# Two kinds of feed-forward pass made one, and the memory products moved into the mixer

### What does this kernel compute?

```python
def swiglu(x, w_gate, w_up, w_down):
    return (jax.nn.silu(x @ w_gate) * (x @ w_up)) @ w_down

def memory_cross_attention(u, m, w_cq, w_ck, w_cv, w_co):
    B, S, _ = u.shape
    M = m.shape[1]                                   # 256
    q = (u @ w_cq).reshape(B, S, 4, 512)
    k = (m @ w_ck).reshape(B, M, 4, 512)
    v = (m @ w_cv).reshape(B, M, 4, 512)
    s = jnp.einsum('bshc,bmhc->bhsm', q, k) * (512 ** -0.5)
    p = jax.nn.softmax(s, axis=-1)
    o = jnp.einsum('bhsm,bmhc->bshc', p, v).reshape(B, S, 2048)
    return o @ w_co

h = x                                                # (4, 2048, 2048) f32
h = h + 0.5 * swiglu(rmsnorm(h, g1), w1_gate, w1_up, w1_down)    # hidden width 5632
h = h + hybrid_mixer(rmsnorm(h, g_mix), positions, w_in, pool_w, pool_scale, w_out)
h = h + memory_cross_attention(rmsnorm(h, g_cross), rmsnorm(mem, g_mem), w_cq, w_ck, w_cv, w_co)
h = h + 0.5 * swiglu(rmsnorm(h, g2), w2_gate, w2_up, w2_down)
out = rmsnorm(h, g_final)
```

### What was edited?

All three passes now use one routine. Their first group (4 blocks) is plain and works on tokens that are multiplied by the gain but not by the norm (in `XB`); the norm factor goes onto the products. The scaled tokens for the block sums (in `XA`) and the sums themselves are made meanwhile. The other 40 blocks take seven products for eight in gate and up, and four of the five remaining groups do so in the down product, as passes 0 and 2 did before. The 64 memory units go into the mixer's list by a table of shares, with their input prepared at the end of pass 1 and kept in scratch memory, and with copies out through two buffers of half the size, by ScalarE. The pool output takes the way through scratch memory as well. The position tables are made in 4 chunks in pass 0 and 4 in pass 1, each with twice the distinct angles, three steps to a pair instead of twelve. Several multiplications by the gain move from VectorE to ScalarE.

```diff
-def ffn_order(gi):
-
-    fs = list(range(gi * G, gi * G + G))
-    if gi == 0:
-        for hf in range(2):
-            for f in fs[:2]:
-                yield ('gate', f, hf)
-                yield ('up', f, hf)
-        fs = fs[2:]
-    for f in fs:
-        for part in ('gate', 'up'):
-            for hf in range(2):
-                yield (part, f, hf)
...
+def open_units(p):
+
+    if p == 1:
+        return [(part, f, hf) for f in range(4) for part in ('gate', 'up') for hf in range(2)]
+    return [(part, f, hf) for f0 in (0, 2) for hf in range(2) for f in (f0, f0 + 1) for part in ('gate', 'up')]
+
+
+def norm_steps(hf):
+    return [('stat', hf), ('root', hf), ('inv', hf)]
 
 
 def scales(hf, ks):
     return [('scale', hf, k) for k in ks]
 
 
-def squares(hf, ks):
-    return [('sq', hf, k) for k in ks]
-
-
-def block_sums():
+def open_steps(p):
+
+    units = open_units(p)
+    plain = [('g',) + u for u in units]
+    post = [('post',) + u for u in units]
+    if p == 0:
+        yield from [('in', 0, k) for k in range(KC)]
+        yield plain[0]
+        yield from norm_steps(0)
+        yield from scales(0, range(4))
+        for i in range(4):
+            yield plain[1 + i]
+            yield from [('in', 1, 4 * i + k) for k in range(2)]
+            yield post[i]
+            yield from [('in', 1, 4 * i + 2 + k) for k in range(2)]
+        yield from norm_steps(1)
+        held = scales(0, range(4, KC)) + scales(1, range(KC))
+        yield from weave([st for i in range(5, 16) for st in (plain[i], post[i - 1])] + [post[15]], held)
+    elif p == 1:
+        yield from plain[:3]
+        yield from norm_steps(0)
+        yield plain[3]
+        yield from norm_steps(1)
+        held = scales(0, range(KC)) + scales(1, range(KC))
+        yield from weave([st for i in range(4, 16) for st in (post[i - 4], plain[i])] + post[12:], held)
+    else:
+        yield from plain[:2]
+        yield from norm_steps(1)
+        held = scales(1, range(KC))
+        yield from weave([st for i in range(2, 16) for st in (post[i - 2], plain[i])] + post[14:], held)
+
+
+def first_sums():
 
     steps = []
     for n in range(4):
-        steps += scales(1, (2 * n, 2 * n + 1)) + scales(1, (8 + 2 * n, 9 + 2 * n)) + [('t', 1, n), ('t', 2, n)]
+        steps += [('t', 1, n), ('t', 2, n)]
+    steps += sums(2, 1)
+    steps += [('t', 3, n) for n in range(4)] + sums(2, 2) + [('t', 4, n) for n in range(4)]
     return steps
...
-    if gi == 0:
-        head = opening(0) + second(0)
-        firsts = [st for st in head if st[0] == 'm']
-        if p == 0:
-            yield from squares(0, range(16)) + [('root', 0), ('inv', 0)] + scales(0, range(16)) + sums(0, 1, 2, 3, 4)
-            for i, st in enumerate(firsts):
-                yield st
-                yield from squares(1, range(4 * i, 4 * i + 4))
-                if i < 2:
-                    yield ('snap',) + st[1:]
-            yield from [('root', 1), ('inv', 1)] + block_sums()
-            yield from [st for st in head if st[0] in ('add', 'silu', 'mul')]
-            yield from opening(1) + second(1)
-        else:
-            yield from sums(0, 1, 2) + opening(0) + [('stat', 1), ('root', 1), ('inv', 1)]
-            yield from firsts[2:] + block_sums()
-            yield from [st for st in second(0) if st[0] in ('add', 'silu', 'mul')] + sums(0, 3, 4)
-        yield from turns_of(3) + turns_of(4)
-        yield from others(0)
-        q = 1
-        if p == 0:
-            yield from [('sum', 1, 'up', 1), ('sum', 2, 'up', 1)] + sums(1, 3, 4)
-            yield from others(1)
-            q = 2
     for n in range(q, last):
         steps = opening(n)
-        if n > 2 and n == q and seven(gi - 1):
+        if n == q and seven(gi - 1):
             steps.append(('sum', 1, 'gate', n))
         if n > 2:
-            steps.append(('sum', 2, 'gate', n))
-        steps += [('sum', 1, 'up', n), ('sum', 2, 'up', n)] + (sums(n, 3, 4) if n < 2 else sums(n, 3))
+            steps += [('sum', 2, 'gate', n), ('sum', 1, 'up', n), ('sum', 2, 'up', n)]
+        steps += sums(n, 3)
         if seven(gi) and n > q:
             steps += acts(n - 1, 1, 2, 3, 4)
         steps += second(n) + others(n, seven(gi) and n == last - 1)
-        if p == 0 and n - 4 in range(16):
-            steps = list(weave(steps, [('ang', n - 4, i) for i in range(12)]))
+        if p < 2 and n - 4 in range(16):
+            steps = list(weave(steps, [('ang', p, (n - 4) // 4, 3 * ((n - 4) % 4) + i) for i in range(3)]))
         yield from steps
...
+MEMORY = [(kind, hh, u) for kinds in (('ck', 'cq'), ('cv', 'co')) for hh in range(4) for kind in kinds for u in range(4)]
+MEMORY_SHARE = (0, 7, 7, 7, 7, 3, 2, 2, 7, 7, 6, 5)
...
-            yield from weave(bulk, held)
+            n = MEMORY_SHARE[3 * j + g]
+            yield from weave(list(weave(bulk, memory[:n])), held)
+            memory = memory[n:]
             held = att_steps(j, g)
-    yield from weave([('wop', i) for i in range(3)], held)
+    yield from weave(memory + [('wop', i) for i in range(3)], held)
...
-MEMORY = [(kind, hh, u) for hh in range(4) for kind in ('ck', 'cq', 'cv', 'co') for u in range(4)]
-
-
-def ffn_steps(p, gi):
-
-    for part, f, hf in ffn_order(gi):
-        yield (part, f, hf)
-        if p == 1 and hf == 1:
-            i = 2 * f + (part == 'up')
-            if i == 5:
-                yield ('mstat', 0, 0)
-            if i >= 6:
-                yield from MEMORY[(i - 6) * 64 // 82:(i - 5) * 64 // 82]
...
-    XN = {'f1o': XA, 'mixo': XA, 'f1w': XB, 'mixw': XB, 'crs': XB, 'f2': XA}
+    SQ = {'f1o': SQF, 'mixo': SQX, 'f1w': SQO, 'mixw': SQW, 'crs': SQC, 'f2': SQG, 'fin': SQX}
+    XN = {'f1o': XB, 'mixo': XA, 'f1w': XB, 'mixw': XA, 'crs': XB, 'f2': XB}
...
+            for st in open_steps(p):
+                if st[0] == 'g':
+                    plain(*st[1:])
+                elif st[0] == 'stat':
+                    stat(name, st[1], 'F')
+            pe_done.also(('open', p))
+            down_units_plain(p, 0)
+            for gi in range(1, len(PAIRS)):
+                turn['F'] = 0
                 for st in fast_steps(p, gi):
-                    if st[0] == 'sq':
-                        hf, c = st[1:]
...
+            elif st[0] in ('ck', 'cv'):
+                kind, hh, u = st
+                if (kind, hh) != ('ck', 0):
+                    last = ('cq', hh - 1) if kind == 'ck' else ('co', hh - 1) if hh else ('cq', 3)
+                    act.wait_ge(pe_done, pe_done.at(last + (3, 1)))
+                act.wait_ge(dve_done, dve_done.at(('scaled', 'mixw')))
+                act.wait_ge(pe_done, pe_done.at(st))
+                nc.scalar.copy(out=KVM[:, u, :], in_=PS[bank_of[st]][:, 0:256]).then_inc(act_done.h, act_done.up(st))
+                emptied[st] = ('act', act_done.n)
+            elif st[0] in ('cq', 'co'):
+                for half in range(2):
+                    unit = st + (half,)
+                    i = staged[unit]
+                    if i >= 2:
+                        act.wait_ge(st_out[i % 2], st_out[i % 2].at(i - 2))
+                    act.wait_ge(pe_done, pe_done.at(unit))
+                    nc.scalar.copy(out=STM[i % 2][:], in_=PS[bank_of[unit]][:].rearrange("p (k c) -> p k c", c=256)
+                                   ).then_inc(act_done.h, act_done.up(('staged', i)))
+                    emptied[unit] = ('act', act_done.n)
...
+        def memory_square(c):
+
+            dve.wait_ge(act_done, act_done.at(('sqm', c)))
+            own()
+            V.tensor_tensor(out=ACM[:], in0=SQM[c % 2][:], in1=ACM[:], op=ALU.add).then_inc(
+                dve_done.h, dve_done.up(('acm', c)))
+
+        def memory_norm(c):
+
+            if c == 0:
+                dve.wait_ge(act_done, act_done.at('rootm'))
+                V.reciprocal(out=RSM[:], in_=RSM[:]).then_inc(dve_done.h, dve_done.up('rsm'))
+                own()
+            col = gain_col['mem'] * KC + c
+            V.scalar_tensor_tensor(out=MN[:, c, :], in0=MF[c // 2][:, c % 2, :], scalar=GN[:, col:col + 1],
+                                   in1=RSM[:], op0=ALU.mult, op1=ALU.mult).then_inc(
+                dve_done.h, dve_done.up(('mn', c)))
...
+            place = {}
+            for st in open_steps(p):
+                if st[0] == 'in':
+                    hf, c = st[1:]
+                    dve.wait_ge(x_in[c][hf], 16)
+                    gained(name, c, hf)
+                    add_square(name, hf * KC + c, c, hf)
+                elif st[0] == 'inv':
+                    inverse(name, st[1])
+                    own()
+                elif st[0] == 'scale':
+                    scaled(name, st[2], st[1])
+                elif st[0] == 'post' and st[1] == 'gate':
+                    key = ('gate', p) + st[2:]
+                    n = place[st[2:]] = len(place)
+                    hf = st[3]
+                    dve.wait_ge(pe_done, pe_done.at(key))
+                    if n >= NSG:
```

(172 more changed lines are left out.)

589 lines of the change are left out of this document (199 added, 390 removed).

### What does the profiler show before the change?

One profiled execution on the slowest core, in us unless ns is written; L12 is line 12 of the kernel. 1 busy time (PEld: TensorE's weight loads), 2 busy tenths in 40 slices (PEclk: granted clock), 3 DMA queues, 4 the chain that ended last, 5 costly groups with the idle time before them and its releaser, 6 DMA issues.

```text
span 3568.3 us, 46754 instructions; the slowest of 8 cores (3552.9 to 3568.3 us)
## 1 busy us (share of the span) xinstructions
PE 3336.3 (93%) x16504; PEld 1645.2 (46%) x16814; DVE 1949.3 (55%) x2998; ACT 730.9 (20%) x1319; POOL 357.7 (10%) x671
## 2 busy tenths in 40 slices
PE   6999898989979999999999999998897999999995
PEld 2444343434455445445445465664343444444442
DVE  5566667675673222222222635557757675766747
ACT  3111110202541001001011224333332112111122
POOL 0110101000101011011111000000100011110111
PEclk8999999999999999999999999999898999999998
DMA  5553536444857578478478443231424355464547
GB/s 138 83 96 69 93 63 98 73 76 80 195 108 127 84 115 141 75 119 143 73 118 138 78 94 63 51 69 37 97 66 82 65 95 95 74 105 72 87 77 173
DMA packets 146099, 337.62 MB, mean 95 GB/s; under 512 B 31312, under 2 KB 45904, under 8 KB 145360
## 3 DMA queue, kind: packets, MB, share of 16 engines
q0 software_dynamic: 96432, 283.88, 48.5%
q1 hardware_dynamic: 49440, 50.72, 4.9%
HBM read 589.02 MB, written 20.97 MB: 171 GB/s over the span
## 4 chain that ended last, share of the span: by engine, by line
PE 80%; DVE 10%; DMA 5%; issue 4%; ACT 1%; DVEq 0%; SPq 0%; ACTq 0%; POOL 0%; another core or an unknown queue 0%; POOLq 0%
PE ps L967 24%; PE ps L827 17%; PE ps L911 10%; PE ps L851 8%; PE ps L877 4%; PE ps L1107 4%; PE ps L762 3%; PE ps L835 3%; DMA wfm<-w1gu 2%; PE ps L1183 2%; DMA scr_t<-pf 1%; DVE XA L1557 1%; PE ps L1126 1%; PE ps L804 1%; PE ps L813 1%
## 5 line engine op out<-in xcount | busy, mean ns | idle before, releaser
L827 PE MATMUL ps<-XB,wfm 128*128 128x512 bf16 x2869 | 646.0, 381 | 22.9 <-DVE sg L1807 18.6
L827 PEld LDWEIGHTS ps<-XB,wfm 128*128 128x128 bf16 x2944 | 289.3, 98 | 359.5 <-issue 27.3
L1308 ACT COPY sgf<-ps 128x512 f32<-128x512 f32 x264 | 152.9, 586 | 882.5 <-PE ps L967 869.2
L967 PE MATMUL ps<-XA,wfm 128*128 128x512 bf16 x1380 | 314.1, 382 | 15.6 <-DVE HB L2106 7.7
L1751 DVE TENSOR_TENSOR sgf<-ps,sgf 128x512 f32<-128x512 f32 x264 | 180.0, 689 | 265.8 <-ACT sgf L1308 212.8
L851 PE MATMUL ps<-actb,wd 128*128 128x512 bf16 x1380 | 303.1, 379 | 1.5
L1618 DVE SCALAR_TENSOR_TENSOR HB<-ps,HB 128x1024 f32<-128x1024 f32 x224 | 270.9, 1222 | 50.5 <-PE ps L911 48.7
L967 PEld LDWEIGHTS ps<-XA,wfm 128*128 128x128 bf16 x1408 | 138.0, 98 | 186.4 <-issue 23.7
L851 PEld LDWEIGHTS ps<-actb,wd 128*128 128x128 bf16 x1408 | 137.8, 98 | 165.9
L2141 POOL DMA_DIRECT2D wfm<-w1gu x176 | 94.2, 535 | 1092.1 <-PE ps L827 368.7
L1355 ACT ACTIVATE sg<-sg 128x512 f32<-128x512 f32 x88 | 55.5, 631 | 708.8 <-DVE sg L1807 708.8
(11 more groups left out here) (241 smaller groups left out, 4507.5 us busy)
## 6 DMA issues: line engine op xcount, KB each, us to landing
wfm<-w1gu POOLq DMA_DIRECT2D x176, 512.0 KB, 7.6
wfm<-w2gu POOLq DMA_DIRECT2D x88, 512.0 KB, 6.7
wdq<-w2q POOLq DMA_DIRECT2D x104, 256.0 KB, 7.5
wdq<-w1q POOLq DMA_DIRECT2D x88, 256.0 KB, 8.4
wd<-w1d POOLq DMA_DIRECT2D x64, 352.0 KB, 4.4
wfm<-winqk POOLq DMA_DIRECT2D x32, 512.0 KB, 5.3
HB<-xT_oth SPq DMA_DIRECT2D x32, 256.0 KB, 11.6
HB<-xT_own SPq DMA_DIRECT2D x32, 256.0 KB, 13.6
```

The lines of the kernel that those rows point to most:

```text
L827: ins = nc.tensor.matmul(ps[:], wt[:, k, :], XN[name][:, k, hs(hf)], start=k == 0, stop=k == KC - 1)
L967: ins = nc.tensor.matmul(ps[:], wt[:, at, :], rhs, start=i in (1, 2, 5) and k == 0, stop=k == 7, skip_group_check=True)
L1308: nc.scalar.copy(out=slot(i, part, q)[:], in_=PS[bank_of['a', p, part, q]][:]).then_inc(act_done.h, act_done.up(('snap', p, i, part, q)))
```

### How fast was the old version?

| | before |
|---|---|
| time, median of 3 runs | 3567.55 us |
| span of the profiled execution | 3568.3 us |
| spans of the eight cores | 3552.9 to 3568.3 us |
| TensorE busy | 3336.3 us (93%) |
| VectorE busy | 1949.3 us (55%) |
| ScalarE busy | 730.9 us (20%) |
| mean granted clock of TensorE, slowest core | 0.971 |

### Faster or slower?

The edit saved 2.9% of the run time.

The kernel after takes 3463.58 us (median), against 3567.55 us before: ratio 0.9708, 95% interval 0.9689 to 0.9727, so 2.9% faster. That is 104 us where 200 were forecast, outside the range of 3325 to 3430. Some executions of every kernel here ran with a disturbed die and took longer: ratios and intervals leave them out, a median of three to five times counts one of them, which moves it by about 1 us at most (the three others of the kernel after took 3460.1 to 3464.6 us), and where only one or two others remain their times are given singly.

A forecast was written before the change was run, and what follows sets the result against it. The prediction took TensorE, busy 93% of the span, to bound the kernel. Its terms summed as 3567.5 - 97 - 15 - 21 - 45 - 19 - 5 = 3365 us; it predicted 3368 us, range 3325 to 3430.

The forecast's parts named there:

- Pass 1 with seven products for eight: In pass 1, 448 fewer TensorE products at about 0.22 us: -97 us; its 18.6 us start wait goes: -15.
- First group of pass 0 on unscaled tokens: Pass 0's second group starts at 128 us instead of 149, plain products needing only 16 unscaled chunks: -21 us.
- Pass 2's start: In pass 2's first group, 384 products that start at once take about 88 us: -19 us.
- Position tables: Later pass 0: a quarter of the chunks, begun a third of a pair later, gives back 45 of 60 us.
- Memory units in the mixer: Memory products, some 110 us, move from pass 1 into the mixer's idle time; copies cost some: -5 us net.
- The strongest way to end slower: Mixer: each of 64 memory units waits 5 us for store and tile, 320 us; kernel 3685 us; chance 0.01.

### Why was the prediction right in direction and wrong in size?

The forecast was 3368 us, a gain of 200 us; the kernel after took 3463.6 us. The main cause of the measured gain is the work taken off TensorE, 384 fewer 128x512 products (448 fewer in pass 1, 64 more in the first groups of passes 0 and 2) of 0.216 us or 83 us, and the middle of pass 0, 60 us shorter, of which 42 came back when the angle steps alone were moved so that VectorE waited less for the positions. The main cause of the shortfall is that the 64 memory units, which cost hardly more than their work in pass 1 (all of that pass left TensorE 24 us idle, 18.6 of them at its start), cost 198 us in the mixer's attention stretch for 111 us of work: with the units left out the stretch took 324.3 us in place of 522.1, and the kernel 3267.8 us in place of 3463.6. Some 6 of the 198 us are attention products that the stage boundary counts differently.

- **Pass 1 with seven products for eight** (forecast -97 us for 448 fewer products, -15 for its wait at the start, and the units' 110 us leaving): right in mechanism, 18 us too much. The pass fell from 1045.0 to 840.8 us, 204 where these make 222. The 18.6 us wait at the start went, but TensorE's idle time only fell from 23.8 to 18.5 us, since new small waits came: 5.9 us each at the start and the end, 5.5 us for the memory tokens' sum of squares. Its busy time fell by 199 us where 97 and 110 make 207. VectorE was busy for 580 us in place of 352, and between those ends TensorE waited for it for only 8 us.
- **First group of pass 0 on unscaled tokens** (forecast -21): right in mechanism, -13 us. VectorE still feeds the first products: TensorE waited 21.4 us in 27 places for the tokens multiplied by the gain, and 11.7 us for its first weight tile. Pass 2's start, forecast at -19 for products "that start at once", gave 12: they did not start at once, TensorE waited 7.7 us for VectorE's last sum into the residual (`HB`), as it did before.
- **Position tables** (forecast -45): right in mechanism, and larger, 741.4 to 681.0 us. That VectorE stopped for the round trip of a chunk, and TensorE for VectorE, is shown by the kernel before with only the twelve steps moved to the second half of each pair: 3522.7 us, 47 less than before, with the work unchanged; VectorE's waits for positions fell from 70 to 24 us.
- **Memory units in the mixer** (forecast: the units' work is unchanged and fills part of the mixer's idle time, their copies through two small buffers cost some, -5 net): this step failed. In place of gaining 5 us the units cost 82 us beyond their work: 193 us to the end of the mixer's output projection, for 111 us of work. The argument was a mean, 19 us idle in 200, as if an engine's idle time were free to fill. But the attention lists of TensorE, ScalarE and VectorE go hand in hand through 3 + 2 + 3 PSUM banks and five weight buffers, and a unit needs a bank, a buffer, a turn of ScalarE and a store in each. The strongest way to end slower, stores and tiles waited for at 5 us a unit, had the right kind of cost at about four times its size (the units' cost beyond their work was 82 to 87 us, some 1.3 us a unit), and stood in the sum only as part of the -5.
- **Which wait it is**: no single one. With stores that ScalarE does not wait for the kernel took 3444.7 us (19 less), with a quarter of each memory tile loaded 3433.9 and 3440.7 (23 to 30 less; ScalarE waited 11 us for stores in place of 46), with five or six units a block in place of up to seven 3436.6 (27 less), with the units in the other ring of banks 3451.0 and 3454.6 (9 to 13 less, hardly clear of the noise), and with the first, third and fourth edit together 3428.3 and 3428.7 (35 less). Each takes away its own waits, and the next in line then ends last. The clock went with the idle time: the stretch was granted 0.92 of 2.4 GHz with 90 us idle, 0.94 with 61 to 71 us idle, 0.97 with 34 us idle and no units. What the clock costs by itself was not measured.
- **Not foreseen**: the output projection and the cross-attention became 11 and 12 us shorter. Some 6 of the 11 are the boundary's. TensorE waited 3.7 us in the one and 7.2 us in the other for VectorE's sum of squares (`ACC`) in the kernel before, and does not in the kernel after. The gain's multiplication moved there from VectorE to ScalarE in the same change; that this freed VectorE in time wasn't tested by itself.

The misses add up: the mixer took 192 us more to the end of its output projection where 105 were forecast (+87), pass 1 +18, the starts of passes 0 and 2 +8 and +7, against -15 for the tables and -12 for the cross-attention, and +3 between the passes: 96 us, by which the forecast's sum of 3365 us misses the profiled 3461.5 us.

What stays open is the last 44 us or so of the stretch (485.0 us, less 324.3 without the units, 111 of work and 6 of the boundary), which the three edits together did not take away.

### What carries over to other kernels?

Idle time of the bottleneck engine in a stage is not room for work: read what it waits for there, and whether the added work needs the same banks, buffers and in-order turns; work that cost hardly more than its busy time under one ring of eight banks cost nearly double (198 us for 111) where three engines alternate. In a ring of n weight buffers the tile n places after one that is held long can't be loaded ahead, so a change of order alone (7 to 5 or 6 units a block) gave 27 us. A store-and-reload chain inside another engine's list wants its next use placed a round trip after the issue: half a pair later was worth 47 us.

### What did the runs show that was not expected?

- Stores of 128 KB to scratch memory landed in anything from 1.8 to 19.4 us, median 3.8, beside a weight stream of 118 GB/s, and in a median of 2.2 us beside 75 GB/s. The page "Trainium Kernel Development and Optimization" of the Trainium skill, section "Key Constraints", says that DMAs of all issuing queues share the same 16 engines and interleave; the traces agree: these stores go out by SyncE and the weights by GpSimd, and with fewer bytes of weights the stores landed sooner. Two buffers were too few to hide them.
- Causes of waits did not add up: 19, 27 and 11 us alone made 35 together.
- Of the 87 us that the units cost beyond their work in the stretch, 56 were idle time and 30 busy time: some 6 of these are the boundary's attention products, and the others go with the granted clock, 0.92 in place of 0.97 without the units (290 us scaled from 0.97 to 0.92 and 111 us from full clock to 0.92 make 25 us more, an estimate).
